# Storing the weighed activations of twelve of 32 expert groups in the up phase, and taking those groups first in the down phase

### What is the reference?

```python
def peer_ffn(h, w_query, qnorm_g, subkeys, u, v):
    ...
        g = jax.nn.softmax(sc, axis=-1).reshape(PEER_BLOCK, PEER_HEADS * PEER_TOPK)
        e = e.reshape(PEER_BLOCK, PEER_HEADS * PEER_TOPK)
        a = jax.nn.gelu(jnp.einsum('td,ted->te', hb, u[e]).astype(jnp.float32), approximate=False)
        return jnp.einsum('te,ted->td', (g * a).astype(hb.dtype), v[e])
```

### What does the change do?

The last twelve groups (20 to 31) are treated apart. In the up phase their gates are loaded (768 KB a group), VectorE multiplies gelu's output by them, the two bf16 halves are made at once, and the halves are stored to HBM (786 KB a group) in place of the activations. The down phase takes these twelve groups first, in places j = 0 to 11: for them it loads `v` and the ready halves, and neither activations nor gates, and VectorE only makes the low half of `v`. Then come groups 0 to 19 as before. The gathered rows are dealt out anew: none in places 0 and 1, six in each of places 2 to 11, then four and three by turns, and three in each of the last four. The 16 rows of the sample tokens fall in places 2 to 11, two in each of the first six and one in each of the last four. GpSimd issues its gathers in the same order, and VectorE adds the first rows of a place between the pieces of `v_lo` of that place. Three semaphores between instructions that other waits already order are dropped.

```diff
+EARLY = 20
+NEARLY = (NG - EARLY) * GC
+ORDER = list(range(EARLY, NG)) + list(range(EARLY))
+WEIGHED = [g >= EARLY for g in ORDER]
+TILE_ROWS = [0, 0] + [6] * 10 + [4, 3] * 8 + [3] * 4
+TILE_FIRST = [min(TSLOTS, sum(TILE_ROWS[:j])) for j in range(NG + 1)]
+SAMPLE_ROWS = [0 if j < 2 or not WEIGHED[j] else 2 if j < 8 else 1 for j in range(NG)]
+SAMPLE_FIRST = [min(TOPK, sum(SAMPLE_ROWS[:j])) for j in range(NG + 1)]
+assert TILE_FIRST[NG] == TSLOTS and SAMPLE_FIRST[NG] == TOPK
+
 AT_EXP = 21
 AT_TABLES = 24
 AT_GATES = 27
-AT_V = 84
+AT_V = 77
 AT_PREPARE = 112
-AT_ROWS = 4
...
-    w_hi = [put(f"w_hi{b}", [P, GC, DENSE], BF16, (E0 + 12288, F0)[b]) for b in range(2)]
-    w_lo = [put(f"w_lo{b}", [P, GC, DENSE], BF16, (E0 + 15360, F0 + 3072)[b]) for b in range(2)]
+    w_hl = [put(f"w_hl{b}", [P, 2, GC, DENSE], BF16, (E0 + 12288, F0)[b]) for b in range(2)]
     w_f = [put(f"w_f{b}", [P, DENSE], F32, T0 + 38912 + 1536 * b) for b in range(2)]
+
+    g_up = [put(f"g_up{b}", [P, NBLK, GC, TB], F32, E0 + 6144 * b) for b in range(2)]
+    w_up = [put(f"w_up{b}", [P, 2, GC, DENSE], BF16, (D0 + 1024, T0 + 32768)[b]) for b in range(2)]
     vrow = [put(f"vrow{b}", [DB * H, D], F32, C0 + 4096 * b) for b in range(ROWS)]
...
             def store_activations(g):
                 sp.wait_ge(a_gelu, GC * (g + 1))
-                sp.dma_start(d_act[g], act_f[g % 2][:, :, 0:DENSE]).then_inc(a_stored[g % 2], 16)
+                if g < EARLY:
+                    sp.dma_start(d_act[g], act_f[g % 2][:, :, 0:DENSE]).then_inc(a_stored[g % 2], 16)
                 kept = d_acts[GC * P * KEPT * g:GC * P * KEPT * (g + 1), :].rearrange("(c p b) o -> p c (b o)", p=P, b=KEPT)
                 sp.dma_start(kept, act_f[g % 2][:, :, DENSE:NT]).then_inc(as_stored[g % 2], 16)
+
+            def load_gates_up(g):
+                if g >= EARLY + 2:
+                    sp.wait_ge(w_prod, GC * (g - EARLY - 1))
+                sp.dma_start(g_up[g % 2][:, :, :, :], d_gate[:, :, GC * g:GC * (g + 1), :].rearrange(
+                    "a p e t -> p a e t")).then_inc(gu_in[g % 2], 16)
+
+            def store_w(g):
+                sp.wait_ge(wlo_done, GC * (g - EARLY + 1))
+                sp.dma_start(d_w[g - EARLY], w_up[g % 2][:, :, :, :].rearrange("p x c t -> p (x c t)")
+                             ).then_inc(w_stored[g % 2], 16)
 
...
-            def load_v(g):
-                if g >= 2:
-                    sp.wait_ge(vlo_done, 4 * (g - 1))
-                sp.dma_start(v_raw[g % 2][:, :, :].rearrange("p c d -> p (c d)"), I["v"][g]).then_inc(v_in[g % 2], 16)
+            def load_v(j):
+                if j >= 2:
+                    sp.wait_ge(vlo_done, 4 * (j - 1))
+                sp.dma_start(v_raw[j % 2][:, :, :].rearrange("p c d -> p (c d)"), I["v"][ORDER[j]]).then_inc(v_in[j % 2], 16)
 
             def load_activations(g):
                 if g >= 2:
-                    sp.wait_ge(w_prod, GC * (g - 1))
+                    sp.wait_ge(w_prod, NEARLY + GC * (g - 1))
+                else:
+                    sp.wait_ge(w_stored[1 - g], 16 * (NG - EARLY) // 2)
                 sp.wait_ge(a_stored[g % 2], 16 * (g // 2 + 1))
                 sp.dma_start(a_in[g % 2][:, :, :], d_act[g]).then_inc(aa_in[g % 2], 16)
 
             def load_gates(two):
+                sp.wait_ge(w_prod, NEARLY + 2 * GC * max(0, two - 1))
                 sp.dma_start(g_in[two % 2][:, :, :, :], d_gate[:, :, 2 * GC * two:2 * GC * (two + 1), :].rearrange(
                     "a p e t -> p a e t")).then_inc(gg_in[two % 2], 16)
+
+            def load_w(j):
+                if j >= 2:
+                    sp.wait_ge(w_used, j - 1)
+                g = ORDER[j] - EARLY
+                sp.wait_ge(w_stored[g % 2], 16 * (g // 2 + 1))
+                sp.dma_start(w_hl[j % 2][:, :, :, :].rearrange("p x c t -> p (x c t)"), d_w[g]).then_inc(ww_in[j % 2], 16)
 
 
...
                 if n == AT_V:
                     for b in range(2):
                         sp.wait_ge(g_stored[b], 16 * (NBLK // 2))
+                    load_gates_up(EARLY)
+                    load_gates_up(EARLY + 1)
                     load_v(0)
-                    load_activations(0)
-                    load_gates(0)
-                    load_activations(1)
+                if n % GC == 1 and n // GC + 1 >= EARLY + 2 and n // GC + 1 < NG:
+                    load_gates_up(n // GC + 1)
+                if n % GC == 2 and n // GC - 1 >= EARLY:
+                    store_w(n // GC - 1)
+                if n == AT_PREPARE:
+                    load_w(0)
                 if n == NKEYS - GC - 2:
                     sp.wait_ge(ulo_done, 4 * (NG - 1))
                     load_v(1)
             sp.wait_ge(a_made, NKEYS)
-            load_gates(1)
-            for g in range(2, NG):
-                load_v(g)
-                load_activations(g)
-                if g % 2 == 0 and g >= 4:
-                    load_gates(g // 2)
+            load_w(1)
+            load_gates(0)
+            store_w(NG - 1)
+            for j in range(2, NG):
+                load_v(j)
+                if WEIGHED[j]:
+                    load_w(j)
+                else:
+                    load_activations(ORDER[j])
+                    if ORDER[j] % 2 == 0 and ORDER[j] + 2 < EARLY:
+                        load_gates(ORDER[j] // 2 + 1)
...
-            for s in range(TSLOTS):
-                tile_row(s)
-                if s + BATCH < TSLOTS:
-                    tile_dot(s + BATCH)
-                if s >= 5 and s % 4 == 1 and (s - 5) // 4 < TOPK:
-                    sample_row((s - 5) // 4)
+            for j in range(2, NG):
+                for s in range(TILE_FIRST[j], TILE_FIRST[j + 1]):
+                    tile_row(s)
+                    if s + BATCH < TSLOTS:
+                        tile_dot(s + BATCH)
+                for s in range(SAMPLE_FIRST[j], SAMPLE_FIRST[j + 1]):
+                    sample_row(s)
 
...
-            def w_high(n):
-                g, c = n // GC, n % GC
-                act.wait_ge(w_prod, n + 1)
-                if g == 1 and c == 0:
-                    act.wait_ge(a_made, NKEYS - GC)
-                A(w_hi[g % 2][:, c, :], w_f[n % 2][:, :], ACT.Copy).then_inc(whi_done, 1)
+            def w_high_up(i):
+                g, c = EARLY + i // GC, i % GC
+                act.wait_ge(w_prod, i + 1)
+                if c == 0 and g >= EARLY + 2:
+                    act.wait_ge(w_stored[g % 2], 16 * ((g - EARLY) // 2))
+                A(w_up[g % 2][:, 0, c, :], w_f[i % 2][:, :], ACT.Copy).then_inc(whi_done, 1)
+
+            def w_high(j, c):
+                i = NEARLY + GC * ORDER[j] + c
+                act.wait_ge(w_prod, i + 1)
+                if c == 0:
+                    act.wait_ge(w_used, j - 1)
+                A(w_hl[j % 2][:, 0, c, :], w_f[i % 2][:, :], ACT.Copy).then_inc(whi_done, 1)
 
 
...
-            def weigh(n):
-                g, c = n // GC, n % GC
+            def weigh_up(i):
+                g, c = EARLY + i // GC, i % GC
+                v.wait_ge(a_gelu, EARLY * GC + i + 1)
+                if c == 0:
+                    v.wait_ge(gu_in[g % 2], 16 * ((g - EARLY) // 2 + 1))
+                if i >= 2:
+                    v.wait_ge(wlo_done, i - 1)
+                tt(w_f[i % 2][:, :].rearrange("p (a t) -> p a t", a=NBLK),
+                   act_f[g % 2][:, c, 0:DENSE].rearrange("p (a t) -> p a t", a=NBLK), g_up[g % 2][:, :, c, :],
+                   ALU.mult).then_inc(w_prod, 1)
+
+            def w_low_up(i):
+                g, c = EARLY + i // GC, i % GC
+                v.wait_ge(whi_done, i + 1)
+                tt(w_up[g % 2][:, 1, c, :], w_f[i % 2][:, :], w_up[g % 2][:, 0, c, :], ALU.subtract).then_inc(wlo_done, 1)
+
+            def weigh(j, c):
+                g = ORDER[j]
+                i = NEARLY + GC * g + c
                 if c == 0:
                     v.wait_ge(gg_in[g // 2 % 2], (g // 4 + 1) * 16)
                     v.wait_ge(aa_in[g % 2], (g // 2 + 1) * 16)
-                    if g >= 2:
-                        v.wait_ge(w_used, g - 1)
-                tt(w_f[n % 2][:, :].rearrange("p (a t) -> p a t", a=NBLK),
-                   a_in[g % 2][:, c, :].rearrange("p (a t) -> p a t", a=NBLK), g_in[g // 2 % 2][:, :, n % (2 * GC), :],
+                    v.wait_ge(w_used, j - 1)
+                v.wait_ge(wlo_done, i - 1)
+                tt(w_f[i % 2][:, :].rearrange("p (a t) -> p a t", a=NBLK),
+                   a_in[g % 2][:, c, :].rearrange("p (a t) -> p a t", a=NBLK), g_in[g // 2 % 2][:, :, (g % 2) * GC + c, :],
                    ALU.mult).then_inc(w_prod, 1)
 
-            def w_low(n):
-                g, c = n // GC, n % GC
-                v.wait_ge(whi_done, n + 1)
-                tt(w_lo[g % 2][:, c, :], w_f[n % 2][:, :], w_hi[g % 2][:, c, :], ALU.subtract).then_inc(wlo_done, 1)
+            def w_low(j, c):
+                i = NEARLY + GC * ORDER[j] + c
+                v.wait_ge(whi_done, i + 1)
```

(107 more changed lines are left out.)

### What did one profiled run look like?

How to read it: one execution, slowest core, us unless ns; L and a number is a source line. 1 busy time by engine, 2 the same in 40 slices (tenths; PEclk the granted TensorE clock), 3 DMA queues, 4 the chain that set the end, 5 groups by cost and what they waited for, 6 DMA issues and landing times.

```text
span 2026.2 us, 30821 instructions
## 1 busy us (share of the span) xinstructions
PE 1931.0 (95%) x12688; PEld 1391.6 (69%) x12688; DVE 1214.1 (60%) x2590; ACT 571.5 (28%) x986; POOL 559.5 (28%) x528
## 2 busy tenths in 40 slices
PE   8999999998989999999999999999969899999998
PEld 5733434666878888888888888888735555555555
DVE  5656635444279699375555512114137888898876
ACT  1002122321012332334443323233122333333331
POOL 0000200000015367000000000000177788888851
PEclk9999977756989999999999999999989999999999
DMA  3322611200201133545555546434359999999992
GB/s 151 95 83 83 200 47 38 84 0 3 103 26 60 43 147 129 180 173 209 209 209 209 209 168 255 163 126 163 136 210 353 360 353 335 363 356 377 383 388 90
DMA packets 112429, 368.23 MB, mean 182 GB/s; under 512 B 12329, under 2 KB 69913, under 8 KB 100513
## 3 DMA queue, kind: packets, MB, share of 16 engines
q1 hardware_dynamic: 86288, 291.17, 38.4%
q0 software_dynamic: 26000, 75.10, 11.0%
HBM read 301.35 MB, written 64.88 MB: 181 GB/s over the span
## 4 chain that ended last, share of the span: by engine, by line
PE 67%; DMA 10%; DVE 10%; POOL 8%; issue 4%; ACT 1%; SPq 1%; DVEq 0%; ACTq 0%; POOLq 0%
PE psum L1823 31%; PE psum L1579 29%; DMA g_in<-d_gate 8%; POOL t_dots L641 4%; POOL trow L647 3%; PE psum L1869 2%; PE psum L1845 2%; DVE t_acc L1505 2%; DMA trow<-in_v,t_vrow 2%; PE psum L1654 2%; PE psum L1585 1%; DVE u_lo L1327 1%; POOL s_dots L659 1%; DVE v_lo L1477 1%; DVE w_f L1486 1%
## 5 line engine op out<-in xcount | busy, mean ns | idle before, releaser
L1823 PE MATMUL psum<-h_hi,u_hi 128*128 128x260 bf16 x2048 | 393.8, 273 | 2.5 <-DVE u_lo L1327 1.8
L1823 PE MATMUL psum<-h_lo,u_hi 128*128 128x260 bf16 x2048 | 393.7, 273 | 0.0
L1823 PE MATMUL psum<-h_hi,u_lo 128*128 128x260 bf16 x2048 | 393.6, 273 | 0.0
L1869 PE MATMUL psum<-w_hi,v_hi 128*128 128x384 bf16 x1024 | 339.8, 332 | 50.0 <-DVE w_lo L1493 49.5
L641 POOL DMA_INDIRECT t_dots<-d_acts,t_arow x128 | 167.5, 1309 | 688.9 <-DMA d_acts<-act_f 650.2
L1327 DVE TENSOR_TENSOR u_lo<-u_raw,u_hi 128x1024 bf16<-128x1024 f32 x128 | 151.4, 1216 | 326.5 <-ACT u_hi L812 326.4
L1869 PE MATMUL psum<-w_lo,v_hi 128*128 128x384 bf16 x1024 | 339.6, 332 | 0.0
L1869 PE MATMUL psum<-w_hi,v_lo 128*128 128x384 bf16 x1024 | 339.4, 331 | 0.0
L647 POOL DMA_INDIRECT trow<-in_v,t_vrow x128 | 204.7, 1599 | 59.3 <-issue 32.9
L1823 PEld LDWEIGHTS psum<-h_lo,u_hi 128*128 128x128 bf16 x2048 | 198.1, 97 | 31.0
L1823 PEld LDWEIGHTS psum<-h_hi,u_lo 128*128 128x128 bf16 x2048 | 198.2, 97 | 30.6
(11 more groups left out here) (354 smaller groups left out, 2219.5 us busy)
## 6 DMA issues: line engine op xcount, KB each, us to landing
u_raw<-in_uT SPq DMA_DIRECT2D x32, 2048.0 KB, 10.4
v_raw<-in_v SPq DMA_DIRECT2D x32, 2048.0 KB, 10.3
wr<-in_w SPq DMA_DIRECT2D x13, 2048.0 KB, 7.7
d_act<-act_f SPq DMA_DIRECT2D x32, 768.0 KB, 3.9
d_gate<-stage SPq DMA_DIRECT2D x12, 2048.0 KB, 6.3
a_in<-d_act SPq DMA_DIRECT2D x32, 768.0 KB, 13.2
g_in<-d_gate SPq DMA_DIRECT2D x16, 1536.0 KB, 21.2
d_acts<-act_f SPq DMA_DIRECT2D x32, 272.0 KB, 4.8
```

What stands on the lines that cost most here:

```text
L1823: mm = pe.matmul(upair[n % 2][:, f, 0:HALF], w[g % 2][:, k, c * P:(c + 1) * P], hs[:, k, halves[f]], start=(k == 0 and x == 0), stop=(k == ...
L1869: mm = pe.matmul(ybank[m][:, 0:DENSE], w[g % 2][:, c, m * P:(m + 1) * P], z[g % 2][:, c, :], start=(g == 0 and c == 0 and x == 0), stop=(g ...
```

### How long did it take before?

| What | Value |
|---|---|
| Time, median of 3 runs | 2032.19 us (2031.83 to 2041.94) |
| Time of the profiled execution | 2028.04 us |
| Its span | 2026.2 us |
| TensorE busy | 1931.0 us (95%) |
| VectorE busy | 1214.1 us (60%) |
| ScalarE busy | 571.5 us (28%) |
| GpSimd busy | 559.5 us (28%) |
| Down phase, first to last of its matmuls | 1454.0 to 2022.6 us |
| Waits of TensorE in it that the profile names | 49.5 us, 14 times, on `w_lo`; the longest 19.7 us |

### Did it help?

Change in run time: +1.9%.

The changed kernel takes 2073.59 us (median of 4 runs), the kernel before 2032.01 us. The ratio is 1.0188, with a 95% interval of 1.0125 to 1.0251: it is slower, by about 1.9%. One of the four runs took 3958.35 us; the ratio leaves it out, while the median of 2073.59 still counts it. The profiled execution took 2058.85 us, its span 2057.0 us (before: 2028.04 and 2026.2).

A forecast was written before the change was run, and what follows sets the result against it. TensorE is held by its feeders, in places 2 to 11 by GpSimd's gathers: first row 1506 + 190, landing 9.4, VectorE about 3, so place 11 at 1708; then 334 and 4 of ending, span 2046. Predicted 2050 us, range 2022 to 2076.

The forecast's parts named there:

- the new dealing: Down phase, places 2 to 11: 14 gathers a place tie TensorE to GpSimd, 21 us a place against 15.6.
- The gain: Up phase: new products at no cost; down phase: twelve groups' gates not loaded (9.4 MB, about 27 us of DMA) nor weighed.
- The pace of GpSimd: Down phase: 1.49 us a gather, so 190 us for the 127 gathers ahead of place 11's third row.
- The start of the rows: Down phase: the first gathered row is issued at 1506 us, as before.
- The last step to place 11: After its third row's issue at 1696: landing 9.4 us, VectorE about 3 us, so a start at about 1708.
- Place 2: Down phase: the first rows hold it until about 1518 us, within the same chain.
- The last 21 places: End of the down phase: 3.4 rows each and less DMA, 15.9 us each, 334 us.
- The strongest way to a faster kernel: GpSimd issues every 1.26 us, place 11 starts at 1678, about 2014 us; chance of faster by over 0.5%: 0.2.

The follow-up runs named there:

- both dealings with added traffic: Changed kernel with rows dealt as before, and with its own dealing, each plus two useless 2 MB transfers on SyncE's queue: 2017.06 and 2071.78 us.

### Why was the prediction right, and which steps of it were wrong?

**The outcome, and its main cause.** The forecast was slower, 2050 us in a range of 2022 to 2076; measured were 2073.59 us against 2032.01, ratio 1.0188 (1.0125 to 1.0251), and 2069.17 against 2030.64 when the changed kernel was measured once more. (Place j below is the j-th group that the down phase takes, counted from 0.) The forecast blamed the new dealing, six gathered rows and one or two sample rows in each of places 2 to 11 (before: none ahead of place 3, then four or five in each): they tie TensorE to the pace at which GpSimd issues gathers. That is the main cause. With the rows alone dealt out as before, and everything else of the change kept, the kernel took 2006.72 us against 2069.17 in the same job; with the new dealing alone, the kernel before took 2131.69 against 2030.64. TensorE's places 2 to 11 took 20.3 us each in the changed kernel and 15.6, the full rate, with the old dealing. Of the 58 us by which the down phase is longer with the new dealing, 47 lie in places 2 to 11 and 23 in place 1, and 11 come back behind them; what place 1 counts for is told below.

**The gain was there, and most of it was lost again.** Making the bf16 halves of twelve groups early, in the up phase (the early halves), was forecast to save time in the down phase at no cost in the up phase. The up phase took 733.7 us for 733.8. With the new dealing both times, the kernel was 62.5 us faster with the early halves than without them (2069.17 against 2131.69). With the old dealing places 2 to 31 took 484 us with the early halves and 536 in the kernel before, 52 less; but place 1 took 62.7 us in place of 16.6, for a reason told below, and the whole down phase fell only from 568.6 to 562.6 us. The median time fell by 24 us (ratio 0.9896, 0.9830 to 0.9963). Of the 27 us by which the spans of the two traces differ, 21 lie ahead of the down phase, where the early part has two lengths (last section) whatever the change. How much of the 1.0% belongs to the change stays open.

**The pace of GpSimd was sized too low, and tied to the wrong thing.** The forecast took 1.49 us a gather, from 100 us of the trace before, and expected a faster pace with less other traffic. Between the first row and the third row of place 11 lie 127 gathers, and they took 219.8 us, 1.73 each. This is the largest mis-sized term: 219.8 us in place of 190. Of it 15.9 us is a pause in which all eight row buffers were full; but with the gathers held back until place 1 was done there was no such pause, and they took 215.9 us, 1.70 each. The traces show what the pace goes with, and it is not the traffic but VectorE's work. Of the 2,304 gathers in the eight traces, 651 began with VectorE idle for 0.95 us: they took 0.94 us each and never over 1.08, and the 437 of them with the DMA engines at 0.8 or more took 0.95 and never over 0.98. The 1,267 that began with VectorE busy for at least 95% of that time took 1.71 each, the longest 13.7. For the changed kernel, ahead of place 11 (columns as in the first table of stretches: the fifth pair is GpSimd, the third VectorE, the last three clock, DMA share and GB/s):

```profile
1694.00:1702.00 8.00, 8.00 (x45) 4.59 (x44) 0.00 (x0) 2.42 (x3) 6.17 (x7) 0.88 1.00 401
```

VectorE was idle, the DMA engines were full, and the six gathers that began here took 0.91 to 0.96 us each; from 1535 to 1599 us, with VectorE busy 52.21 of 64 us and the DMA engines at 0.91, they took 1.37. It fits that in the kernel before with the new dealing, where VectorE also weighs the activations, the same 127 gathers took 259.2 us, 2.04 each. No run changed VectorE's work alone, so this is read from the traces and not tested. It means that rows piled into a place slow the gathers that bring them: adding them is VectorE's work.

**The start of the rows was put at 1506 us and was 1481.6, and that was luck.** Nineteen of the 24 us are the earlier start of the whole down phase, which no part of the change explains, since the kernel before with only the new dealing also began at 1435.4. It hid the error in the pace: place 11 was forecast for 1708 us and began at 1716.9, but counted from the start of the down phase that is 254 us forecast and 282.0 measured. With the rows from 1506 and the measured terms behind them, the sum would have been 2082 us, outside the range (an estimate: 1506 + 219.8 + 15.5 to the start of place 11 + 336.5 + 4).

**The last step to place 11** was put at 9.4 us for the landing of its third row and 3 of VectorE, and took 15.5 us from that row's issue. VectorE wasn't waiting for this row: it still had to wait until 1707.0 for the sample row of place 10, issued at 1695.1, and then made its four pieces with three rows between them.

**Place 2 was forecast for about 1518 us, and a phenomenon was missed.** It began at 1535.1 because TensorE took 84.5 us for place 1, 69 more than its 15.6: its matmuls came up to 3.5 us apart without any wait (the crawl). The third row of place 2 had been added by 1492.4. Against the trace before, the crawl is the largest single difference, and yet it is not what makes this kernel slow: places 2 to 5 then found their rows waiting and ran at 15.6 to 16.7 us each, and the gathers, which set place 11, ran on beside it. With the gathers held back until place 1 was done there was no crawl, and the kernel was slower still, 2090.76 us: the gathers began 28 us later than in the changed kernel's repeat, and place 11 began 20 us later. From the pace in that run, the crawl costs the changed kernel some 6 us (an estimate: with the first row at 1482.5 as in the repeat, 215.9 us for the 127 gathers and 15.8 from there, place 11 would begin at 1714.2 in place of 1720.6). With the old dealing, where nothing else holds TensorE behind it, its 47 us are nearly all in the time; that size is argued from the trace.

**The last 21 places** were forecast at 15.9 us each, 334 us, and took 336.5 with the ending of the matmuls. With fewer rows for VectorE and GpSimd TensorE ran unhindered, as said. In places 12 to 31 that gave back 28.9 us against before.

**The strongest way to a faster kernel** was GpSimd issuing every 1.26 us with less other traffic. Its gathers came at that pace from 1482 to 1522 us, when VectorE was busy 13.0 of 40 us, and again from 1694 to 1702, when VectorE was idle with the DMA engines full; over the whole term they did not, and less traffic is not what it takes.

The Trainium skill, page "Perfetto Trace Analysis", section "DMA Instruction — SWDGE (GPSIMD)", says that the profiled end of such an instruction is the end of descriptor generation and not of the movement. The trace agrees: the median gather took 1.28 us on GpSimd, while in the trace before a row landed 9.4 us after its issue (median). Both must be in a sum: the one sets the pace, the other is added once.

### What carries over to other kernels?

When work is made lighter in some stages, don't fill them with other work by adding up one engine's busy time: six rows and two sample rows fit VectorE's 15.6 us, but their 14 gathers take 23.8 us (at the 1.70 measured without a pause) on the engine that issues them. Take the pace of an engine from a stretch in which the engines beside it do what they will do after the change: here a gather took 0.94 us beside an idle VectorE and 1.71 beside a busy one. In the in-order stream of a critical engine, work that waits for a second queue belongs behind what TensorE waits for next, here behind the last piece of `v_lo`; that order was not tried, and as each place's rows would still stand ahead of the next place's pieces, it would loosen the tie by three rows and not remove it. And time a redistribution alone: joined to the early halves it turned a kernel that took 2006.72 us into one that took 2069.17, with 2030.64 before.

### What did the runs show of the hardware?

**TensorE can issue slowly while GpSimd gathers (the crawl).** In six of the eight traces matmuls of the down phase's second group had no wait and still came up to 3.5 us apart (2.8 in two traces, 4.2 in one), in place of 0.16: the changed kernel and its repeat, the change with the rows dealt as before, the kernel before with the new dealing, and both dealings with added traffic. The matmuls fell out of step 17 to 19 us after GpSimd's first gather in all six, when 39 to 66 of the group's 96 had been issued, and the last late one came 5 to 8 us after the end of GpSimd's last gather before it paused for a full ring. For the changed kernel, GpSimd's timeline:

```profile
1520.78 0.95 POOL L693 DMA_INDIRECT trow<-in_v,t_vrow  x1 [0.30 <-issue]
1522.03 0.96 POOL L687 DMA_INDIRECT t_dots<-d_acts,t_arow  x1 [0.30 <-issue]
1539.16 1.69 POOL L693 DMA_INDIRECT trow<-in_v,t_vrow  x1 [16.18 <-DVE t_acc L1579]
```

The last gather before the pause starts at 1522.03, and TensorE's matmuls are dense again from 1531. With the gathers held back until that group was done, it didn't crawl. But gathers are not enough: in the trace of the kernel before, GpSimd gathered through the second and third groups (12 gathers from 1486 to 1501 us), and TensorE ran at full rate, 92 matmuls in these 15 us. Later groups of the same traces crawl for a few us or not at all. What else it needs stays open. The early halves are no condition, since the kernel before crawled with the new dealing alone; nor is a lowered clock, which came after the first gap; nor a silent SyncE queue, since the crawl began with the DMA engines at 0.99 in one trace, and in another went on while they were busy all the time. The kernel before has only one trace. In it and in its version with the new dealing the first gather comes 7.0 us after the down phase begins, and no gathered row is yet issued where the second began to crawl; what differs there is that VectorE already stood waiting for its first row, while in two of the crawling traces it was at work. So whether the kernel before crawls in other executions isn't known either. No run here tried other kinds or numbers of gathers beside plain matmuls.

**A gather on GpSimd is slow beside a busy VectorE, and not beside busy DMA engines.** It took 0.94 us where VectorE was idle for its first 0.95 us (651 gathers, at most 1.08) and 1.71 us on average where VectorE was busy (1,267 gathers, up to 13.7); between two of them GpSimd leaves 0.30 us. All 118 gathers over 2.1 us began beside a busy VectorE. This is a count over the eight traces; which VectorE instructions do it was not tried.

**The clock fell behind the crawl, not ahead of it.** The first gap of 0.39 us stands at 1457.88 with matmuls of 0.33 us, which is the level of 2.4 GHz; only from some 1461 us do they take 0.48, and the granted clock of 1457 to 1531 is 0.52, so nearly all at 1.2 GHz. The Trainium skill, page "TensorE: Matmul & The Clock Gate", Part 1, gives 1.2 GHz as the state of an idle array; the trace agrees so far as the array here was mostly idle, busy for 18.97 of 74 us.

**The early part has two lengths.** Ahead of the down phase 1433 to 1437 us pass in six of the eight traces, and 1453 to 1454 in two (the kernel before, and the change with the old dealing and added traffic). They part where TensorE's clock stays low: from 284 to 323 us the granted clock was 0.51 in the kernel before, with 83 matmuls, and 0.97 in the changed kernel, with 153. Both lengths come with either early code: the kernel before with the new dealing had the short one, and the change with the old dealing and added traffic the long one. Why an execution has one or the other stays open. A comparison of two traces by their spans alone is off by up to 20 us here; the down phase has to be measured from its own start.
